# A decoder trunk on one core: which engine makes the low half of every fourth block while the first expert table is read

## The chip, the cores and the metric

The kernel is one program on one core of a Trainium2 chip. The metric is device time in microseconds (us) of that core. Five engines run beside each other, each in the order of its own program, and wait for each other by semaphores: TensorE (PE; its weight loads are shown as PEld), VectorE (DVE), ScalarE (ACT), GpSimd (POOL) and SyncE (SP), whose queue issues nearly all transfers from HBM.

## The reference, cut to what matters

The model has two layers on 256 tokens of 1024 channels, in f32. Each layer has a mixer (four attention or scan groups) and then the channel part, which retrieves experts by product keys. Only the channel part is touched:

```python
q = (t @ w_q).reshape(T, PEER_HEADS, 2, PEER_DKEY // 2)          # 8 heads, two halves of 128
s1 = jnp.einsum('thd,kd->thk', q[:, :, 0], sk1); s2 = jnp.einsum('thd,kd->thk', q[:, :, 1], sk2)
v1, i1 = lax.top_k(s1, 16); v2, i2 = lax.top_k(s2, 16)
cand = (v1[..., :, None] + v2[..., None, :]).reshape(T, PEER_HEADS, 256)
vc, ic = lax.top_k(cand, 16)
expert = take(i1, ic // 16) * 128 + take(i2, ic % 16); gate = softmax(vc)
a = einsum('td,thkd->thk', t, u_tab[expert]); w = gate * gelu(a)
y = einsum('thk,thkd->td', w, v_tab[expert])
```

The kernel gathers nothing. It multiplies all 16384 rows of the first table `u_tab` with all tokens, applies the GELU, weighs the result by a grid of gates that is zero where an expert was not picked, and multiplies with all rows of the second table `v_tab`.

## The kernel before, in words

**Blocks and slots.** All weights come as blocks of 128 x 1024 f32 (512 KB) in one stream, through a ring of four slots (`ring`, `RING` = 4). In the channel part TensorE works in fp32r, and f32 accuracy is kept by splitting each block in two. ScalarE copies it to `split_hi`, rounded to fp32r (`high`, line 688), and the low half is `split_lo` = block - high (`low`, line 471). Both have four slots as well (`SPLIT` = 4), and block n of the stretch uses slot n % 4 of each. For each block TensorE runs 24 matmuls of 128 x 256 (`exact`, lines 1489 to 1491): eight slices of the contraction, each as hi x hi, hi x lo and lo x hi.

**The stretch that the change touches.** In each layer it has `EARLY` = 148 blocks, numbered here from 0: the 16 of the query projection (`PQ`, two for each head), the 128 of the first expert table, and the first four of the second table. Before the change GpSimd makes all 148 low halves, in a loop over four slots (lines 474 to 476), one instruction and one count of `lo_ready` each. Three engines depend on that count. SyncE fetches block n + 4 into the ring slot when low half n is made (`segment`, line 428). TensorE waits for it ahead of each block (lines 1513 and 1523). And ScalarE rounds block n + 4 once TensorE is done with block n: in the projection after it has copied the projection's result (lines 702 and 703), in the table once a pair of blocks is multiplied (`gelus`, lines 710 to 716), followed by the GELU of that pair.

**Projection and scores.** TensorE runs the projection head by head (lines 1510 to 1516): the two blocks of head h, then `keys(h - 1)`, which multiplies the query of the head before with the subkeys. ScalarE copies the scores out (`sc{h}_{i}`, line 706; i is the half of the tokens).

**Picking.** VectorE makes the split of the activations (lines 1076 to 1079), and then picks (lines 1082 to 1120). For i = 0 and 1 it goes through the eight heads: two top-16 of 128 (`max`, `max_index`, `match_replace`), their 256 sums (line 1095), and the top-16 of these. The heads of i = 0 wait for their scores (line 1085), and those of i = 1 follow with no wait. After eight heads come seven short operations on the indices (lines 1103 to 1109), and then for w = 0 and 1 a comparison of 128 x 2048 (line 1114), eight multiplies of 128 x 256 (line 1117) and a sum over 16 (line 1120). The softmax's end (lines 1124 to 1126) waits for ScalarE's exponential, which stands after the first 72 table blocks in ScalarE's program (line 722). TensorE turns the picks ahead of table block 104 (line 1536).

**After the table.** One-hot columns are made by VectorE (line 1137), ScalarE (line 740) and GpSimd (line 482), TensorE makes grids of gates from them (line 1556), and VectorE weighs the GELUs with these. GpSimd's first such step comes after its last low half in program order. Then comes the second table, where VectorE makes the low halves itself (line 1169), with the same instruction that GpSimd has at line 471.

Of the kernel before, what the change touches and what calls it, by code (L numbers as in the profile page):

```python
# [18 lines left out]
F32 = mybir.dt.float32  # L19
# [31 lines left out]
RING = 4  # L51
SPLIT = 4
# [19 lines left out]
EARLY = PQ + KEYS + SPLIT  # L72
LATE = KEYS - SPLIT


# [82 lines left out]
def build(nc, stream, s5w, consts, mixc, small, vec, pos, x_in, out):  # L158
    with ExitStack() as ctx:
# [3 lines left out]
        def sem(name):  # L163
            return ctx.enter_context(nc.semaphore(name))
# [216 lines left out]
        ada_filled = [sem(f"ada_filled{i}") for i in range(2)]  # L381
        hi_ready, lo_ready, h_split = sem("hi_ready"), sem("lo_ready"), sem("h_split")
        vhi_ready, v_ready, v_used = sem("vhi_ready"), sem("v_ready"), sem("v_used")
# [9 lines left out]
        def early_at(l):  # L393

            return mix_at(l) + MIX
# [3 lines left out]
        def _(sp):  # L399
# [26 lines left out]
            for l in range(DEPTH):  # L426
                segment(mix_at(l) + RING, MIX, block_used, l * MIX)
                segment(early_at(l) + RING, EARLY, lo_ready, l * EARLY)
                late = early_at(l) + EARLY
# [22 lines left out]
        def _(pool):  # L452
            gp = nc.gpsimd
            for l in range(DEPTH):
# [19 lines left out]
                with pool.Fori(0, EARLY // SPLIT, 1) as i:  # L474
                    for j in range(SPLIT):
                        low(i, j)
# [296 lines left out]
        def _(dve):  # L773
# [83 lines left out]
            for l in range(DEPTH):  # L857
# [222 lines left out]
                dve.wait_ge(h_split, (l + 1) * KT)  # L1080

                for i in range(TT):
                    for h in range(PH):
                        if i == 0:
                            dve.wait_ge(act_taken, taken_count(l, f"sc{h}_1")[1])
# [27 lines left out]
                    for w in range(2):  # L1113
                        link(v.tensor_tensor(hot3, icf[:, w, :, :].rearrange("p h k -> p (h k)").unsqueeze(2).broadcast_to([P, P, PK]),
                                             iota[:, 0:PK].unsqueeze(1).broadcast_to([P, P, PK]), ALU.is_equal))
                        for h in range(PH):
                            last = v.tensor_tensor(hot[:, h, :, :], hot[:, h, :, :],
                                                   idxf[:, h, w, :].unsqueeze(1).broadcast_to([P, PK, PK]), ALU.mult)
                        link(last)
                        link(v.tensor_reduce(res[:, i, w, :], hot3, AX_X, ALU.add))  # L1120

                for i in range(TT):
                    dve.wait_ge(gate_exp, TT * l + i + 1)
# [4 lines left out]
                    dve.wait_ge(picked, TT * l + i + 1)  # L1128

                dve.wait_ge(pick_ready, TT * (l + 1))  # L1130
                g3 = grid[:, :].rearrange("p (a t) -> p a t", a=KEYS)
# [59 lines left out]
        def _(pe):  # L1191
# [74 lines left out]
            for l in range(DEPTH):  # L1266
# [226 lines left out]
                def times_h(dst, s, first=False):  # L1493
# [6 lines left out]
                    return last  # L1500

                def keys(h):
                    pe.wait_ge(act_taken, taken_count(l, f"pq{h}_1")[1])
# [6 lines left out]
                for h in range(PH + 1):  # L1510
                    for w in range(2):
                        if h < PH:
                            pe.wait_ge(lo_ready, l * EARLY + 2 * h + w + 1)
                            times_h(free_region(l, f"pq{h}_{w}"), (2 * h + w) % SPLIT, first=(h + w == 0)).then_inc(region_filled, 1)
                    if h:
                        keys(h - 1)
# [4 lines left out]
                def expert_rows(i, first_turn):  # L1521
                    for j in range(8):
                        pe.wait_ge(lo_ready, i * 8 + (l * EARLY + PQ + j + 1))
                        if j % 2 == 0 and not first_turn:
# [40 lines left out]
                pe.wait_ge(w_ready, quads * (l + 1))  # L1565
                pe.wait_ge(lo_ready, (l + 1) * EARLY)
                for b4 in range(4):
# [160 lines left out]
```

## Time and profile before

| what | value |
| --- | --- |
| time, median of 3 runs | 2521.72 us (2521.64 to 2522.34) |
| span of the profiled execution, first to last instruction | 2525.9 us |
| mean granted TensorE clock in it | 0.946 |
| busy PE, DVE, ACT, POOL | 2230.9, 1553.5, 1185.2, 1123.5 us |
| read from HBM | 375.46 MB, mean 150 GB/s |
| layer 0, projection and first table | about 347 to 784 us of the span |
| layer 1, the same stretch | about 1579 to 2016 us |

How to read it: the profiled execution gives no second time of its own beside its span, and that span is 4.2 us (0.17%) over the median of the runs. All times of instructions below are of that one execution, from the start of its span. A busy share says how long an engine had an instruction in flight. TensorE's matmuls overlap, so that the count in a window is a better measure of its pace than their durations. An instruction's duration on VectorE or GpSimd includes time in which it was issued but held.

### The profile page before, as it was taken

The page shows a single profiled execution, that of the slowest core. Times are in us where ns is not written, and L with a number is a line of the kernel's source. Part 1 is how long each engine was busy: PE and PEld are TensorE (multiplying, and loading weights), DVE is VectorE, ACT ScalarE, POOL GpSimd, SP SyncE. Part 2 cuts the span into 40 slices and gives each one's busy share as a digit, 9 for nine tenths or more (in the row PEclk, how much of TensorE's full clock was granted, in tenths as well). Part 3 has the DMA queues.
Part 4 walks back from the last instruction along what each step waited for, and adds up shares of the span by engine and source line. Part 5 has one row for each costly group of instructions (what it writes and reads, how often), then busy time and mean ns, then how long its engine had stood idle before and what let it go on. Part 6 is the DMA issues. An engine that isn't in the chain of part 4 may idle for free.

```text
span 2525.9 us, 46629 instructions
## 1 busy us (share of the span) xinstructions
PE 2230.9 (88%) x16556; PEld 2138.3 (85%) x16556; DVE 1553.5 (62%) x2319; ACT 1185.2 (47%) x2092; POOL 1123.5 (44%) x472
## 2 busy tenths in 40 slices
PE   5797789999997589999998967999999956999998
PEld 4686679999996588989997856899999955999998
DVE  7577348993004977888885952699800088555554
ACT  8522434555545743333433232455554476444443
POOL 0002036988886545555550301588988854000000
PEclk9798789999998999999998987999999999999999
DMA  7632144555553036556553312345555500555553
GB/s 264 216 115 78 45 141 134 183 179 187 183 181 102 0 116 218 206 209 224 208 215 120 125 34 92 125 151 190 181 180 181 182 17 0 175 182 182 183 183 108
DMA packets 103456, 378.58 MB, mean 150 GB/s; under 512 B 11489, under 2 KB 11873, under 8 KB 102881
## 3 DMA queue, kind: packets, MB, share of 16 engines
q1 hardware_dynamic: 102672, 373.74, 43.3%
q10 hardware_dynamic: 720, 4.00, 0.4%
q8 instruction: 40, 0.66, 0.1%
q14 instruction: 24, 0.19, 0.0%
HBM read 375.46 MB, written 2.23 MB: 150 GB/s over the span
## 4 chain that ended last, share of the span: by engine, by line
PE 34%; issue 24%; POOL 23%; DVE 12%; DMA 3%; ACT 2%; POOLq 1%; DVEq 1%; SPq 0%; ACTq 0%
POOL split_lo L471 19%; PE bank L1489 7%; PE bank L1490 7%; PE bank L1491 7%; PE bank L1556 3%; PE bank L1278 3%; POOL hots L482 2%; DVE w_lo L1170 2%; DMA ring<-stream 1%; DVE hots L1137 1%; PE bank L1241 1%; DVE split_lo L1169 1%; POOL ada_acc L498 1%; DMA ada_ring<-stream 1%; DVE hots L1135 1%
## 5 line engine op out<-in xcount | busy, mean ns | idle before, releaser
L471 POOL TENSOR_TENSOR split_lo<-ring,split_hi 128x1024 fp32r<-128x1024 f32 x296 | 729.3, 2489 | 246.6 <-ACT split_hi L688 246.3
L1489 PE MATMUL bank<-h_hi,split_hi 128*128 128x256 f32 x2304 | 657.0, 285 | 29.7 <-DVE h_lo L1079 21.3
L1490 PE MATMUL bank<-h_lo,split_hi 128*128 128x256 f32 x2304 | 654.4, 284 | 0.0
L1491 PE MATMUL bank<-h_hi,split_lo 128*128 128x256 f32 x2304 | 654.4, 284 | 0.0
L1489 PE MATMUL bank<-w_hi,split_hi 128*128 128x256 f32 x2048 | 589.4, 288 | 14.2 <-DVE w_lo L1170 14.2
L1490 PE MATMUL bank<-w_lo,split_hi 128*128 128x256 f32 x2048 | 586.8, 287 | 0.0
L1491 PE MATMUL bank<-w_hi,split_lo 128*128 128x256 f32 x2048 | 586.5, 286 | 0.0
L1169 DVE TENSOR_TENSOR split_lo<-ring,split_hi 128x1024 fp32r<-128x1024 f32 x248 | 375.3, 1513 | 251.6 <-ACT w_hi L764 251.6
L1489 PEld LDWEIGHTS bank<-h_hi,split_hi 128*128 128x128 f32 x2304 | 444.5, 193 | 34.7 <-issue 18.6
L763 ACT ACTIVATE split_hi<-ring 128x1024 fp32r<-128x1024 f32 x248 | 262.5, 1059 | 448.9 <-PE bank L1491 416.0
L1491 PEld LDWEIGHTS bank<-h_hi,split_lo 128*128 128x128 f32 x2304 | 444.8, 193 | 0.0
L1490 PEld LDWEIGHTS bank<-h_lo,split_hi 128*128 128x128 f32 x2304 | 444.8, 193 | 0.0
L688 ACT ACTIVATE split_hi<-ring 128x1024 fp32r<-128x1024 f32 x296 | 298.4, 1050 | 274.0 <-PE bank L1491 273.7
L1489 PEld LDWEIGHTS bank<-w_hi,split_hi 128*128 128x128 f32 x2048 | 400.8, 196 | 17.1 <-DVE w_lo L1170 17.1
L1490 PEld LDWEIGHTS bank<-w_lo,split_hi 128*128 128x128 f32 x2048 | 400.8, 196 | 0.1
L1491 PEld LDWEIGHTS bank<-w_hi,split_lo 128*128 128x128 f32 x2048 | 400.6, 196 | 0.0
L1135 DVE TENSOR_TENSOR hots<-K,pick 128x256 f32<-128x256 f32 x64 | 54.1, 846 | 307.4 <-ACT pick L732 224.5
L1556 PE MATMUL bank<-hots 128*128 128x128 f32 x1024 | 137.8, 291 | 105.8 <-POOL hots L482 105.8
L1556 PEld LDWEIGHTS bank<-hots 128*128 128x128 f32 x1024 | 126.5, 202 | 117.1 <-DVE grid L1142 88.3
L1170 DVE TENSOR_TENSOR w_lo<-grid,w_hi 128x256 fp32r<-128x256 f32 x248 | 188.6, 760 | 0.0
L482 POOL TENSOR_TENSOR hots<-hots,pick 128x1024 f32<-128x1024 f32 x64 | 123.3, 1928 | 103.9 <-DVE hots L1137 103.9
L740 ACT ACTIVATE hots<-K,pick 128x128 f32<-128x128 f32 x384 | 119.1, 388 | 56.0 <-PE bank L1556 56.0
(267 smaller groups left out, 2776.9 us busy)
## 6 DMA issues: line engine op xcount, KB each, us to landing
ring<-stream SPq DMA_DIRECT2D x658, 512.0 KB, 3.3
ada_ring<-stream SPq DMA_DIRECT2D x48, 512.0 KB, 4.8
spill<-tables ACTq DMA_DIRECT2D x1, 1152.0 KB, 5.4
tables<-spill ACTq DMA_DIRECT2D x1, 1152.0 KB, 7.2
xT<-x_in SPq DMA_DIRECT2D x1, 1024.0 KB, 10.2
s5raw<-s5w ACTq DMA_DIRECT2D x2, 512.0 KB, 5.7
y_out<-hT SPq DMA_DIRECT2D x1, 1024.0 KB, 3.9
KM<-mixc SPq DMA_DIRECT2D x1, 576.0 KB, 8.3
```

The source lines that it names most:

```text
L471: gp.tensor_tensor(split_lo[:, j, :], ring[:, (e0 + j) % RING, :], split_hi[:, j, :].bitcast(F32), ALU.subtract)\
L482: gp.tensor_tensor(hotA[j], hotA[j], pick[:, 2, bass.ds(i * 16 + 8 * j, 8)].unsqueeze(2).broadcast_to([P, 8, P]), ALU.mult).then_inc(hot_r ...
L688: nc.scalar.activation(split_hi[:, n % SPLIT, :], ring[:, (e0 + n) % RING, :], ACT.Copy).then_inc(hi_ready, 1)
L740: last = nc.scalar.activation(hotB[j][:, t, :], iota, ACT.Abs, scale=-1.0, bias=pick[:, 1, bass.ds(n * 8 + t, 1)])
L763: nc.scalar.activation(split_hi[:, j, :], ring[:, s, :], ACT.Copy)
L1135: v.tensor_tensor(hotB[j][:, 0:2, :], iota.unsqueeze(1).broadcast_to([P, 2, P]), pick[:, 1, bass.ds(n * 8, 2)].unsqueeze(2).broadcast_to([ ...
L1169: v.tensor_tensor(split_lo[:, j, :], ring[:, (late + j) % RING, :], split_hi[:, j, :].bitcast(F32), ALU.subtract)
L1170: v.tensor_tensor(w_lo[:, j, :], grid[:, bass.ds(i * (SPLIT * T) + (SPLIT + j) * T, T)], w_hi[:, j, :].bitcast(F32), ALU.subtract).then_in ...
L1489: mm(dst, hi, x_hi, start=start, stop=False, skip_group_check=not group)
L1490: mm(dst, hi, x_lo, start=False, stop=False, skip_group_check=not group)
L1491: return mm(dst, lo, x_hi, start=False, stop=stop, skip_group_check=not group)
L1556: last = mm(bank[:, j, t * P:t * P + P], hotB[j // 2][:, s, :], hotA[j // 2][:, s, :], start=True, stop=True)
```

## The change

The low half of every block n with n % 4 == 3 moves from GpSimd to VectorE. There are 37 of these in each layer, counted on a new semaphore `lo_made`; GpSimd makes the other 111, counted on `lo_ready` as before. SyncE and TensorE wait for one or the other by the block's number. VectorE's 37 are placed by `next_low()` in its program: block 3 ahead of the picking; in i = 0 blocks 7, 11 and 15 ahead of heads 2, 4 and 6; blocks 19 and 23 right after the comparisons of w = 0 and w = 1; in i = 1 blocks 27, 31, 35 and 39 ahead of heads 0, 2, 4 and 6, and 43 and 47 after its two comparisons; blocks 51 to 87 after the picking, ahead of the softmax's end; blocks 91 to 147 after that. The arithmetic and its operands are the same.

```diff
@@ -71,6 +71,7 @@
 
 EARLY = PQ + KEYS + SPLIT
 LATE = KEYS - SPLIT
+LOWS = EARLY // SPLIT * (SPLIT - 1)
 
 
 REGIONS = [("ss1", "act")]
@@ -379,7 +380,7 @@
         spilled, mixc_in, tables_in = (sem(n) for n in ("spilled", "mixc_in", "tables_in"))
         ada_used, ada_scaled, ada_columns = (sem(n) for n in ("ada_used", "ada_scaled", "ada_columns"))
         ada_filled = [sem(f"ada_filled{i}") for i in range(2)]
-        hi_ready, lo_ready, h_split = sem("hi_ready"), sem("lo_ready"), sem("h_split")
+        hi_ready, lo_ready, lo_made, h_split = sem("hi_ready"), sem("lo_ready"), sem("lo_made"), sem("h_split")
         vhi_ready, v_ready, v_used = sem("vhi_ready"), sem("v_ready"), sem("v_used")
         hot_eq, hot_step, column_ready, turned_picks = (sem(n) for n in ("hot_eq", "hot_step", "column_ready", "turned_picks"))
         spill = nc.dram_tensor("spill", (P, HEADS * (P + T) + 3 * T), F32).ap()
@@ -425,7 +426,13 @@
             segment(RING, ADA, ada_used, 0)
             for l in range(DEPTH):
                 segment(mix_at(l) + RING, MIX, block_used, l * MIX)
-                segment(early_at(l) + RING, EARLY, lo_ready, l * EARLY)
+                with sp.Fori(0, EARLY // SPLIT, 1) as i:
+                    for j in range(SPLIT):
+                        if j == SPLIT - 1:
+                            sp.wait_ge(lo_made, i + (l * (EARLY // SPLIT) + 1))
+                        else:
+                            sp.wait_ge(lo_ready, i * (SPLIT - 1) + (LOWS * l + j + 1))
+                        fetch(i * SPLIT + (early_at(l) + RING + j), (early_at(l) + RING + j) % RING)
                 late = early_at(l) + EARLY
                 if l + 1 == DEPTH:
                     segment(late + RING, LATE - RING, v_ready, l * KEYS + SPLIT)
@@ -472,7 +479,7 @@
                         .then_inc(lo_ready, 1)
 
                 with pool.Fori(0, EARLY // SPLIT, 1) as i:
-                    for j in range(SPLIT):
+                    for j in range(SPLIT - 1):
                         low(i, j)
 
                 q0 = T // 8 * l
@@ -1079,8 +1086,22 @@
                     v.tensor_tensor(h_lo[:, k, :], sq[:, k, :], h_hi[:, k, :].bitcast(F32), ALU.subtract).then_inc(h_split, 1)
                 dve.wait_ge(h_split, (l + 1) * KT)
 
+                e0 = early_at(l)
+                lows_done = [0]
+
+                def next_low():
+
+                    n = SPLIT * lows_done[0] + SPLIT - 1
+                    lows_done[0] += 1
+                    dve.wait_ge(hi_ready, l * EARLY + n + 1)
+                    v.tensor_tensor(split_lo[:, SPLIT - 1, :], ring[:, (e0 + n) % RING, :], split_hi[:, SPLIT - 1, :].bitcast(F32),
+                                    ALU.subtract).then_inc(lo_made, 1)
+
+                next_low()
                 for i in range(TT):
                     for h in range(PH):
+                        if h % 2 == 0 and h + i:
+                            next_low()
                         if i == 0:
                             dve.wait_ge(act_taken, taken_count(l, f"sc{h}_1")[1])
                         for w in range(2):
@@ -1113,12 +1134,15 @@
                     for w in range(2):
                         link(v.tensor_tensor(hot3, icf[:, w, :, :].rearrange("p h k -> p (h k)").unsqueeze(2).broadcast_to([P, P, PK]),
                                              iota[:, 0:PK].unsqueeze(1).broadcast_to([P, P, PK]), ALU.is_equal))
+                        next_low()
                         for h in range(PH):
                             last = v.tensor_tensor(hot[:, h, :, :], hot[:, h, :, :],
                                                    idxf[:, h, w, :].unsqueeze(1).broadcast_to([P, PK, PK]), ALU.mult)
                         link(last)
                         link(v.tensor_reduce(res[:, i, w, :], hot3, AX_X, ALU.add))
 
+                while SPLIT * lows_done[0] < PQ + 72:
+                    next_low()
                 for i in range(TT):
                     dve.wait_ge(gate_exp, TT * l + i + 1)
                     link(v.tensor_reduce(gsum, vc[:, i, :, :], AX_X, ALU.add))
@@ -1127,6 +1151,8 @@
                                     gsum.unsqueeze(2).broadcast_to([P, PH, PK]), ALU.mult).then_inc(picked, 1)
                     dve.wait_ge(picked, TT * l + i + 1)
 
+                while lows_done[0] < EARLY // SPLIT:
+                    next_low()
                 dve.wait_ge(pick_ready, TT * (l + 1))
                 g3 = grid[:, :].rearrange("p (a t) -> p a t", a=KEYS)
 
@@ -1499,6 +1525,13 @@
                         last = exact(dst, hi[:, k, :], lo[:, k, :], h_hi[:, k, :], h_lo[:, k, :], k == 0, k == KT - 1)
                     return last
 
+                def wait_low(n, i=0):
+
+                    if n % SPLIT == SPLIT - 1:
+                        pe.wait_ge(lo_made, i * (8 // SPLIT) + (l * (EARLY // SPLIT) + n // SPLIT + 1))
+                    else:
+                        pe.wait_ge(lo_ready, i * (8 // SPLIT * (SPLIT - 1)) + (LOWS * l + n // SPLIT * (SPLIT - 1) + n % SPLIT + 1))
+
                 def keys(h):
                     pe.wait_ge(act_taken, taken_count(l, f"pq{h}_1")[1])
                     for i in range(TT):
@@ -1510,7 +1543,7 @@
                 for h in range(PH + 1):
                     for w in range(2):
                         if h < PH:
-                            pe.wait_ge(lo_ready, l * EARLY + 2 * h + w + 1)
+                            wait_low(2 * h + w)
                             times_h(free_region(l, f"pq{h}_{w}"), (2 * h + w) % SPLIT, first=(h + w == 0)).then_inc(region_filled, 1)
                     if h:
                         keys(h - 1)
@@ -1520,7 +1553,7 @@
 
                 def expert_rows(i, first_turn):
                     for j in range(8):
-                        pe.wait_ge(lo_ready, i * 8 + (l * EARLY + PQ + j + 1))
+                        wait_low(PQ + j, i)
                         if j % 2 == 0 and not first_turn:
 
                             pe.wait_ge(gelu_done, i * 4 + (pairs + j // 2 - 3))
@@ -1563,7 +1596,8 @@
                         gate_grids(i, j, False)
 
                 pe.wait_ge(w_ready, quads * (l + 1))
-                pe.wait_ge(lo_ready, (l + 1) * EARLY)
+                pe.wait_ge(lo_ready, (l + 1) * LOWS)
+                pe.wait_ge(lo_made, (l + 1) * (EARLY // SPLIT))
                 for b4 in range(4):
                     for hf in range(2):
                         mm(bank[:, 4 + b4, hf * T:hf * T + T], zeros[:, :], xT[:, 0, :], start=(hf == 0), stop=False,
```

## Rows read from the trace of the kernel before

**Rows 1.** The page's busy times, and the chain that ended last, by line.

```profile
PE 2230.9 (88%) x16556; PEld 2138.3 (85%) x16556; DVE 1553.5 (62%) x2319; ACT 1185.2 (47%) x2092; POOL 1123.5 (44%) x472
...
POOL split_lo L471 19%; PE bank L1489 7%; PE bank L1490 7%; PE bank L1491 7%; PE bank L1556 3%; PE bank L1278 3%; POOL hots L482 2%; DVE w_lo L1170 2%; DMA ring<-stream 1%; DVE hots L1137 1%; PE bank L1241 1%; DVE split_lo L1169 1%; POOL ada_acc L498 1%; DMA ada_ring<-stream 1%; DVE hots L1135 1%
```

**Rows 2.** Windows: length; PE, PEld, DVE, ACT, POOL busy us (instructions); clock; DMA share, GB/s.

```profile
460.00:600.00 140.00, 140.00 (x1168) 139.93 (x1167) 125.13 (x237) 76.81 (x85) 124.77 (x49) 1.00 0.54 183
412.97:552.81 139.84, 139.37 (x1162) 139.18 (x1162) 134.54 (x285) 74.14 (x83) 117.41 (x47) 1.00 0.52 175
```

**Rows 3.** Waits from 413 to 784 us: engine, line, releaser: total us, times, longest.

```profile
POOL split_lo L471 <- ACT split_hi L688: 57.5, 46, 8.1
```

**Rows 4.** Timeline of TensorE and GpSimd, end of the table: start, us, what.

```profile
792.92 0.56 PE L1556 MATMUL bank<-hots 128*128 128x128 f32 x1 [8.95 <-POOL hots L482]
...
785.15 4.84 POOL L471 TENSOR_TENSOR split_lo<-ring,split_hi 128x1024 fp32r<-128x1024 f32 x2 [1.00 <-ACT split_hi L688]
```

**Rows 5.** The two kinds of low half, line by line: minimum, median and maximum in ns.

```profile
L471 POOL TENSOR_TENSOR split_lo<-ring,split_hi x296: 2346/2408/4467, 336.5 to 2019.6; 128x1024 fp32r<-128x1024 f32 x148
...
L1169 DVE TENSOR_TENSOR split_lo<-ring,split_hi x248: 1209/1227/3429, 914.5 to 2500.9; 128x1024 fp32r<-128x1024 f32 x124
```

**Rows 6.** Timeline of all engines where the projection begins.

```profile
348.89 2.35 POOL L471 TENSOR_TENSOR split_lo<-ring,split_hi 128x1024 fp32r<-128x1024 f32 x1 [5.38 <-ACT split_hi L688]
...
349.03 2.49 DVE L1079 TENSOR_TENSOR h_lo<-grid,h_hi 128x256 fp32r<-128x256 f32 x1
...
351.57 0.19 PEld L1489 LDWEIGHTS bank<-h_hi,split_hi 128*128 128x128 f32 x1 [2.02 <-DVE h_lo L1079]
```

**Rows 7.** Timeline of VectorE and ScalarE in the projection: heads 0, 1, 2, 6; a copy.

```profile
366.33 0.29 DVE L1089 MAX8 vals<-grid 128x8 f32<-128x128 f32 x1 [12.82 <-ACT grid L531]
...
372.26 0.42 DVE L1102 FIND_INDEX8 icu<-vc,wk 128x8 uint32<-128x256 f32 x1
374.10 0.29 DVE L1089 MAX8 vals<-grid 128x8 f32<-128x128 f32 x1 [1.43 <-ACT grid L531]
...
381.88 0.29 DVE L1089 MAX8 vals<-grid 128x8 f32<-128x128 f32 x1 [1.43 <-ACT grid L531]
...
412.97 0.29 DVE L1089 MAX8 vals<-grid 128x8 f32<-128x128 f32 x1 [1.42 <-ACT grid L531]
...
379.90 0.38 ACT L531 ACTIVATE grid<-bank 128x256 f32<-128x256 f32 x1 [1.55 <-PE bank L1491]
```

**Rows 8.** Windows around gaps of TensorE; columns as in rows 2.

```profile
353.70:357.20 3.50, 3.50 (x18) 3.50 (x19) 0.00 (x0) 1.33 (x2) 1.38 (x1) 0.52 0.07 29
...
784.00:793.00 9.00, 0.08 (x1) 0.11 (x1) 4.54 (x2) 7.67 (x17) 8.00 (x5) 0.68 0.58 204
793.00:796.00 3.00, 3.00 (x14) 3.00 (x15) 0.69 (x1) 0.00 (x0) 1.68 (x1) 0.50 0.00 0
796.00:800.00 4.00, 2.94 (x20) 2.75 (x18) 3.17 (x5) 3.10 (x9) 0.83 (x1) 0.81 0.01 2
```

**Rows 9.** Timeline of VectorE after the eight heads.

```profile
432.79 0.23 DVE L1107 TENSOR_SCALAR icu<-icu 128x128 uint32<-128x128 uint32 x1
...
437.88 2.28 DVE L1114 TENSOR_TENSOR grid<-icf,K 128x2048 f32<-128x2048 f32 x1
440.20 13.69 DVE L1117 TENSOR_TENSOR grid<-grid,idxf 128x256 f32<-128x256 f32 x8
453.92 2.29 DVE L1120 TENSOR_REDUCE res<-grid 128x128 f32<-128x2048 f32 x1
...
626.31 0.29 DVE L1124 TENSOR_REDUCE tiny<-vc 128x8 f32<-128x128 f32 x1 [36.92 <-ACT vc L722]
...
741.29 0.47 DVE L1135 TENSOR_TENSOR hots<-K,pick 128x256 f32<-128x256 f32 x1 [112.25 <-ACT pick L732]
```

**Rows 10.** The eight multiplies' line, all 64: minimum, median and maximum in ns.

```profile
L1117 DVE TENSOR_TENSOR grid<-grid,idxf x64: 410/2569/2635, 440.2 to 1816.5; 128x256 f32<-128x256 f32 x64
```

**Rows 11.** The page's transfers: line, count, KB each, us from issue to landing.

```profile
ring<-stream SPq DMA_DIRECT2D x658, 512.0 KB, 3.3
```

## The prediction, made before the change was run

> **What bounds the kernel now.** I read the page first. TensorE is busy 88% of the span, and yet GpSimd's low halves hold 19% of the chain that ended last, more than any other line [rows 1]. That looks like a bound that the change would relieve. The windows of the table stretch say otherwise: TensorE issued 1168 matmuls in 140 us, 0.120 us each, with no gap, so a block of 24 takes it 2.88 us and four blocks 11.5 us [rows 2]. A low half takes GpSimd 2.41 us [rows 5], so four take 9.6 us, and the waits show the slack from the other side: GpSimd waited 57.5 us for ScalarE's high halves in this stretch, and TensorE has no wait for GpSimd in that list [rows 3]. The chain goes through GpSimd only because it comes just behind TensorE in a closed loop. TensorE's pace is the bound, and GpSimd is exposed only at the end: TensorE stops at about 784.0 us and starts its first grid 8.95 us later, behind GpSimd's last two low halves (785.15 to 789.99 us) and its first one-hot step, line 482 [rows 4].
>
> So little can be won. What can be lost is set by VectorE. It was busy 134.5 of the 139.8 us while it picked [rows 2], and now TensorE needs a low half from it for every fourth block, at fixed places between those picks.
>
> **The low half itself.** VectorE has the same instruction at line 1169: 1.21 us at the least, 1.23 in the median; I take 1.25 with its wait. GpSimd sheds 37 x 2.41 = 89 us in each layer [rows 5]. That is worth nothing, since it was waiting anyway [rows 3].
>
> **The start: 2.0 us won.** GpSimd's low half of block 3 ran from 348.89 to 351.24, and a subtraction on VectorE that takes 0.43 us elsewhere took 2.49 us beside it. TensorE waited 2.02 us for that one [rows 6]. Now VectorE makes block 3 after its split, long before TensorE's turn.
>
> **The projection: three gates.** Block 7 must wait until VectorE has picked heads 0 and 1. A head takes 366.33 to 372.68 = 6.35 us [rows 7]. Block 7 ended at about 379.8 (ScalarE's copy began at 379.90), so it began at 376.9. It could now begin at 374.10 + 6.35 + 1.25 = 381.7: 4.8 us late. After that a gate repeats every four blocks: block 7 itself 2.9, then 2.0 until head 2's scores arrive (379.9 to 381.88), 7.8 until head 3's, as now (374.10 to 381.88), 6.35 for head 3, and 1.25: 20.3 us, where four blocks take 15.55 us now. So blocks 11 and 15 add 4.75 us each. Together 14.3 us.
>
> Each gap also costs clock. After a gap of 2.0 us the granted clock was 0.52 for 3.5 us, half of 2.4 GHz, and 18 matmuls went in that time, where 29 would at 0.120 us: 1.3 us lost. After the 9-us gap it was 0.50 for 3 us and 0.81 for the next 4, some 4.5 us at 1.2 GHz: 2.3 us lost [rows 8]. I take 1.9 for each gate, 5.7 for three. Head 6 of i = 0, which began at 412.97, then begins at 412.97 - 2.0 + 14.3 + 5.7 = 431.0 us.
>
> **The table: VectorE in one run up to block 43.** From head 6 on no score is late, and TensorE gets blocks 19, 23, 27, 31, 35, 39 and 43 only as VectorE comes to them. I sum what it must do up to block 43's low half, each at its uncontended duration [rows 7, 9, 10]: ten heads, 63.5; two sets of seven index operations at about 0.25 (the free one took 0.23), 3.6; three comparisons at 2.28, 6.8; 16 multiplies at 0.41 and two sums at 2.29 with their gaps, 11.8. That makes 85.7 us, and seven low halves add 8.8.
>
> The same work took 139.8 us before (412.97 to 552.81), so 54.1 us of it was held time. The multiplies show its form: 0.41 us at the least, 2.57 in the median, which is the free duration plus most of one of GpSimd's [rows 10]. GpSimd was busy 117.4 us in that window [rows 2], so VectorE lost 0.46 us for each busy microsecond of GpSimd. With TensorE held, GpSimd has only three low halves to make between two gates, 6 x 3 x 2.41 = 43.4 us in all. At the same rate that holds VectorE for 20 us; the bounds are 0 and 43.4. Block 43's low half is ready at 431.0 + 85.7 + 8.8 + 20 = 545.5 us.
>
> The Trainium skill, in "SBUF — State Buffer", section "Who interferes with whom", says that an operation on VectorE with two SBUF inputs shares a port with GpSimd's, that whoever issues first has it for the whole instruction, and that the other blocks fully. By that rule taken at its worst all 43.4 us would be lost, and by it too the move relieves the port by only 1.2 us of each 9.6, since the low half holds it on either engine. Rows 10 agree in the form, not in the worst.
>
> Before the change TensorE began block 43 at about 784.0 - 101 x 2.88 = 493.1 us [rows 2, 4]. It begins 52.4 us later, and 54.3 with one more gap's clock.
>
> **After block 43: nothing.** The next gap of VectorE is eight multiplies, a sum, a comparison and a low half: 9.2 us uncontended, 11.5 allowed. Then come low halves alone, one for every four blocks, each ready to start some 5 us before TensorE wants it. They fill idle time: VectorE sat 36.9 us ahead of the softmax's end and 112.3 ahead of its one-hots [rows 9]. The picks are still early for block 104. If VectorE were held longer at block 47, up to 5 us would come back there; that end goes into the range.
>
> **Queues.** SyncE now waits at every fourth fetch for VectorE, with all later fetches behind it. The freed slot's next block is wanted by ScalarE only after block 4k + 3 and the three behind it are multiplied, 11.5 us, and the ring's transfers land 3.3 us after issue [rows 11]: free. TensorE's divided waits are free too. VectorE's new wait is for ScalarE's high half, with all later picks behind it; at each gate up to block 43 VectorE itself is the late one, so that wait costs nothing, and after it no pick is left to hold.
>
> **The end.** GpSimd has one low half fewer in its tail, -2.4, but VectorE's one-hots for the first grid, made long before until now, come after block 147's low half. I put the two at +0.5 together, bounds -2.4 and +3.
>
> **Sum.** Per layer 54.3 + 0.5 = 54.8 us. Layer 1 repeats layer 0's rows, and nothing overlaps the layers: 2 x 54.8 = 109.6 us. Against the span of 2525.9 that gives 2635.5; the median of the runs stands 4.2 us lower, so I predict 2631 us.
>
> **The rivals.**
> - *VectorE gets the port nearly for itself.* GpSimd's three low halves come while VectorE does `max` and its kin, which held no one, and the gaps cost no clock. Per layer 54.8 - 20 - 7.6 = 27.2: 2576 us. For it: heads run at 6.35 us even beside GpSimd's low halves in the projection. Against it: the multiplies and index operations stand where three low halves are due. Chance 0.08.
> - *VectorE is held by every one of GpSimd's operations.* Per layer 54.8 + 23.4: 2678 us. This is the rule of the Trainium skill cited above, read at its strictest. Against it is the rate of 0.46. Chance 0.09.
> - *Not slower.* VectorE's low halves always come before TensorE asks. The point that decides is the time between two of them: it must stay under 15.5 us in the projection and 11.5 in the table. Then the start's 2.0 us and about 2 us at the end are won in each layer: 2514 us. Against it: two heads and a low half are 12.7 + 1.25 = 14.0 us, over 11.5, and heads 6 and 7 with the index operations, a comparison and a low half 18. I find no row for it beyond a misreading of the program's order. Chance 0.03.
>
> **How the numbers follow.** The likeliest case, near 2631, has 0.80. The range takes in most of the held time's span of -20 to +23 us and the clock's, and leaves the far rivals out: 2600 to 2665. A difference of 0.2%, 5 us, is about what a measurement of this kernel can tell from none. Faster by more has 0.03, within it 0.01, slower 0.96.
>
> **What would show it.** In the profile after, TensorE should wait for VectorE's low half at blocks 7, 11 and 15, about 5 us each, and longest at 19 and 43, some 10 us each, with half clock after each gap; heads 2, 4 and 6 should begin 20 us apart; the eight multiplies should take well under 13.7 us in sum; the windows from about 560 us on should show the old pace of 0.120 us a matmul; the table should end near 838 us. The prediction is wrong if TensorE shows no wait for VectorE there, or if such waits go on after block 51.

## The result, and the profile after

The changed kernel takes 2623.86 us (median of 4 runs, 2620.07 to 2627.51) against 2522.03 us before: a ratio of 1.040, 95% interval 1.0387 to 1.0417. The forecast was 2631, with 2600 to 2665 as its range. The profiled execution has a span of 2621.1 us, 2.8 us under the median. That of the kernel before had a span 4.2 us over its median. So the medians lie 101.8 us apart, and the two traces only 95.2.

The page's busy times, and the chain that ended last, by line:

```profile
PE 2250.0 (86%) x16556; PEld 2156.2 (82%) x16556; DVE 1582.9 (60%) x2393; ACT 1185.5 (45%) x2092; POOL 928.9 (35%) x398
...
PE bank L1515 15%; PE bank L1516 15%; PE bank L1517 15%; PE bank L1589 3%; PE bank L1304 3%; POOL hots L489 2%; PE bank L1504 2%; DVE w_lo L1196 2%; DMA ring<-stream 2%; DVE split_lo L1195 2%; DVE hots L1163 1%; PE bank L1267 1%; DVE split_lo L1097 1%; DMA ada_ring<-stream 1%; POOL ada_ring L503 1%
```

GpSimd's low halves are gone from the chain, where they held 19% [rows 1]. GpSimd is 195 us less busy, and the kernel is slower. The new low half on VectorE has only 1% of the chain. Who reads the shares alone sees a relieved bottleneck; the waits show what took its place. Two rows of the waits from 350 to 850 us (engine, line, releaser: total us, times, longest):

```profile
DVE split_lo L1097 <- ACT split_hi L695: 205.4, 25, 9.6
...
PE bank L1515 <- DVE split_lo L1097: 38.3, 7, 9.4
```

TensorE waits seven times for VectorE's low half. Before, its matmuls waited for no low half in these microseconds. The timeline of TensorE in layer 0 (start, duration, the wait ahead of it) gives all seven. They are the first matmuls of blocks 7, 11, 15, 19, 35, 39 and 43:

```profile
379.14 0.58 PE L1515 MATMUL bank<-h_hi,split_hi 128*128 128x256 f32 x1 [4.92 <-DVE split_lo L1097]
401.92 0.58 PE L1515 MATMUL bank<-h_hi,split_hi 128*128 128x256 f32 x1 [4.92 <-DVE split_lo L1097]
425.01 0.58 PE L1515 MATMUL bank<-h_hi,split_hi 128*128 128x256 f32 x1 [4.92 <-DVE split_lo L1097]
451.20 0.58 PE L1515 MATMUL bank<-h_hi,split_hi 128*128 128x256 f32 x1 [9.38 <-DVE split_lo L1097]
502.57 0.39 PE L1515 MATMUL bank<-h_hi,split_hi 128*128 128x256 f32 x1 [3.15 <-DVE split_lo L1097]
517.65 0.39 PE L1515 MATMUL bank<-h_hi,split_hi 128*128 128x256 f32 x1 [1.82 <-DVE split_lo L1097]
538.56 0.58 PE L1515 MATMUL bank<-h_hi,split_hi 128*128 128x256 f32 x1 [9.14 <-DVE split_lo L1097]
```

Two windows show what lies behind the last of them. The first is TensorE alone (busy us, matmuls, clock, DMA); the second has all engines, columns as in rows 2:

```profile
538.56:546.00 7.44, 7.44 (x41) 0.62 0.64 211
```

```profile
560.00:740.00 180.00, 180.00 (x1503) 180.00 (x1501) 41.97 (x22) 100.43 (x112) 111.80 (x47) 1.00 0.55 182
```

After the gap 41 matmuls went in 7.44 us, where 62 go at 0.120 us: 2.5 us lost to a clock of 0.62. Not every gap cost that: after the one of 1.82 us ahead of block 39 the granted clock was 1.00, and TensorE kept its full pace:

```profile
517.65:525.09 7.44, 7.44 (x62) 1.00 0.61 211
```

From 560 us on it is 0.120 us a matmul again, the pace of before [rows 2], and no gate holds any more. VectorE's timeline gives the places of heads 0, 1, 2, 4 and 6 of i = 0 (line 1110 is line 1089 of before) and of the low halves of blocks 27 and 43:

```profile
363.51 0.29 DVE L1110 MAX8 vals<-grid 128x8 f32<-128x128 f32 x1 [10.64 <-ACT grid L538]
371.35 0.29 DVE L1110 MAX8 vals<-grid 128x8 f32<-128x128 f32 x1 [1.50 <-ACT grid L538]
386.29 0.30 DVE L1110 MAX8 vals<-grid 128x8 f32<-128x128 f32 x1 [7.20 <-ACT grid L538]
409.36 0.29 DVE L1110 MAX8 vals<-grid 128x8 f32<-128x128 f32 x1 [7.49 <-ACT grid L538]
431.49 0.29 DVE L1110 MAX8 vals<-grid 128x8 f32<-128x128 f32 x1 [6.53 <-ACT grid L538]
...
471.27 1.23 DVE L1097 TENSOR_TENSOR split_lo<-ring,split_hi 128x1024 fp32r<-128x1024 f32 x1
...
537.28 1.23 DVE L1097 TENSOR_TENSOR split_lo<-ring,split_hi 128x1024 fp32r<-128x1024 f32 x1
```

The end of the table, TensorE's timeline:

```profile
832.56 0.28 PE L1517 MATMUL bank<-h_hi,split_lo 128*128 128x256 f32 x1
...
841.10 5.50 PE L1589 MATMUL bank<-hots 128*128 128x128 f32 x32 [8.27 <-POOL hots L489]
```

So layer 0's stretch, from TensorE's first block (346.94 before, 347.12 after) to its first grid, takes 494.0 us instead of 446.0. Layer 1's takes 495.6 instead of 446.0. That is 97.6 us, against 95.2 by the spans and 101.8 by the medians.

### The profile page after: what moved, and what is told of

Same layout as the page of the kernel before. It is cut to its first block, busy times and chain, and to the rows that moved or that the text cites. A ratio compares the mean times of both kernels' runs of the same rounds, so it can differ in the third digit from the quotient of the medians.

```text
span 2621.1 us, 46571 instructions
## 1 busy us (share of the span) xinstructions
PE 2250.0 (86%) x16556; PEld 2156.2 (82%) x16556; DVE 1582.9 (60%) x2393; ACT 1185.5 (45%) x2092; POOL 928.9 (35%) x398
## 4 chain that ended last, share of the span: by engine, by line
PE 59%; DVE 22%; issue 6%; POOL 5%; ACT 4%; DMA 3%; DVEq 1%; SPq 0%; ACTq 0%; POOLq 0%
PE bank L1515 15%; PE bank L1516 15%; PE bank L1517 15%; PE bank L1589 3%; PE bank L1304 3%; POOL hots L489 2%; PE bank L1504 2%; DVE w_lo L1196 2%; DMA ring<-stream 2%; DVE split_lo L1195 2%; DVE hots L1163 1%; PE bank L1267 1%; DVE split_lo L1097 1%; DMA ada_ring<-stream 1%; POOL ada_ring L503 1%
## 5 line engine op out<-in xcount | busy, mean ns | idle before, releaser
L1515 PE MATMUL bank<-h_hi,split_hi 128*128 128x256 f32 x2304 | 669.0, 290 | 104.6 <-DVE split_lo L1097 78.6
L478 POOL TENSOR_TENSOR split_lo<-ring,split_hi 128x1024 fp32r<-128x1024 f32 x222 | 538.4, 2442 | 530.5 <-ACT split_hi L695 530.4
L1516 PE MATMUL bank<-h_lo,split_hi 128*128 128x256 f32 x2304 | 664.2, 288 | 0.0
L1517 PE MATMUL bank<-h_hi,split_lo 128*128 128x256 f32 x2304 | 664.0, 288 | 0.0
L1515 PEld LDWEIGHTS bank<-h_hi,split_hi 128*128 128x128 f32 x2304 | 455.3, 198 | 110.8 <-DVE split_lo L1097 81.4
L1195 DVE TENSOR_TENSOR split_lo<-ring,split_hi 128x1024 fp32r<-128x1024 f32 x248 | 385.9, 1556 | 244.3 <-ACT w_hi L771 244.3
L1516 PEld LDWEIGHTS bank<-h_lo,split_hi 128*128 128x128 f32 x2304 | 455.8, 198 | 0.0
L1517 PEld LDWEIGHTS bank<-h_hi,split_lo 128*128 128x128 f32 x2304 | 455.0, 197 | 0.0
L1097 DVE TENSOR_TENSOR split_lo<-ring,split_hi 128x1024 fp32r<-128x1024 f32 x74 | 172.4, 2330 | 412.4 <-ACT split_hi L695 411.7
```

Of the source, the lines that this page charges most:

```text
L478: gp.tensor_tensor(split_lo[:, j, :], ring[:, (e0 + j) % RING, :], split_hi[:, j, :].bitcast(F32), ALU.subtract)\
L1097: v.tensor_tensor(split_lo[:, SPLIT - 1, :], ring[:, (e0 + n) % RING, :], split_hi[:, SPLIT - 1, :].bitcast(F32), ALU.subtract).then_inc(l ...
L1195: v.tensor_tensor(split_lo[:, j, :], ring[:, (late + j) % RING, :], split_hi[:, j, :].bitcast(F32), ALU.subtract)
L1515: mm(dst, hi, x_hi, start=start, stop=False, skip_group_check=not group)
L1516: mm(dst, hi, x_lo, start=False, stop=False, skip_group_check=not group)
L1517: return mm(dst, lo, x_hi, start=False, stop=stop, skip_group_check=not group)
```

## The experiments

The edits are shown shortened, as what they do to the places of VectorE's low halves. Where a part of the low halves stays on GpSimd, the waits of SyncE and TensorE are split to match. Ratios are to the kernel before on the same chip, the changed kernel's being 1.040; the medians of one kernel differ by some us between chips (2522 to 2527 for the kernel before). So each run is also judged by its stretch: the time in its trace from TensorE's first block to its first grid, in layer 0 and layer 1. A stretch comes from one execution, and the two layers of one kernel differ by up to 3.9 us, so differences of a microsecond or two need a wait in the trace to stand on. The rest of the span, where the kernels hardly differ, varies from 1624.6 to 1634.3 us between the traces, and the medians carry that. In us:

| kernel | layer 0 | layer 1 |
| --- | --- | --- |
| before | 446.0 | 446.0 |
| changed | 494.0 | 495.6 |
| 1, from block 16 | 477.5 | 481.4 |
| 2, from block 91 | 445.0 | 445.1 |
| 3, in due time | 445.3 | 444.9 |
| 4, no multiplies | 493.0 | 494.1 |
| 5, block 19 early | 495.3 | 495.4 |
| 6, block 43 early | 491.6 | 491.8 |
| 7, a head less | 491.0 | 491.1 |
| 8, only block 3 | 442.4 | 442.5 |
| 9, blocks 3 and 147 | 439.9 | 440.0 |

**1. GpSimd keeps the projection.**

```diff
-next_low()                                  # block 3
-        if h % 2 == 0 and h + i: next_low()
+        if h % 2 == 0 and i: next_low()     # first one is block 19, after the comparison of w = 0
```

> GpSimd keeps all 16 low halves of the projection (blocks 0 to 15), VectorE makes every fourth from block 19 on, at the same places as in the change. Theory 'gates' (TensorE is held where a low half stands behind unfinished picks in VectorE's program): heads 0 to 6 of i = 0 come as before the change, head 6 near 413 us instead of 431.5, and block 43's low half 107 us later as in the changed kernel, near 520; each layer gains 18.5 us back, so about 2587 us. Theory 'load' (VectorE just has too much to do, place does not matter): 4 of 37 low halves fewer, about 11% of the loss, so about 2613 us.

Measured: 2587.72 us, ratio 1.024 (1.0223 to 1.0257). That is 36 us less than the changed kernel by the medians, as the first theory had it, and 41 by the ratios. The stretches are 16.5 and 14.2 us shorter, 30.7 together, where 37 were expected. Two of the waits that are left in layer 0, at blocks 19 and 43, in TensorE's timeline:

```profile
429.31 0.58 PE L1542 MATMUL bank<-h_hi,split_hi 128*128 128x256 f32 x1 [9.46 <-DVE split_lo L1120]
...
519.21 0.58 PE L1542 MATMUL bank<-h_hi,split_hi 128*128 128x256 f32 x1 [7.49 <-DVE split_lo L1120]
```

What follows: the projection's part is 14 to 20 us in each layer, by one measure or the other, and the table's part stands by itself. This is net of the start's gain, which is given up here: TensorE waits 1.72 us for VectorE's split again, as before the change.

**2. VectorE only from block 91 on, after all its picks.**

```diff
-next_low()  # twelve places ahead of and within the picks, ten right after them
+            # none up to block 87; 15 low halves, blocks 91 to 147, after the softmax's end
```

> VectorE makes every fourth low half from block 91 on, after all its picks; GpSimd makes the first 88 and three of four after. Theory 'gates': no low half stands behind a pick, so no gate at all: 2521 us, give or take 4. Theory 'load or port' (VectorE's low half itself, or its hold on GpSimd, slows the loop): 15 of 37 low halves remain, so up to 40% of the loss, about 2563 us.

Measured: 2523.91 us, ratio 0.9997 (0.9983 to 1.0012). TensorE has no wait for VectorE's low half. So VectorE's low half, and whatever it does to GpSimd, cost nothing that can be measured where nothing stands ahead of it. It wins nothing that can be measured either.

**3. All 37 on VectorE, in due time.**

```diff
+due = start, h0_1, h0_3, h0_5, h0_7, p0, m0_0, w0_1, m0_1, r0_1,      # blocks 3 to 39
+      h1_1, c1_2, h1_4, c1_5, h1_7, p1, m1_0, w1_1, m1_1, r1_1        # blocks 43 to 79
```

Here h0_1 is ahead of head 1 of i = 0, c1_2 in the middle of head 2 of i = 1, p after the index operations, w after the comparison, m after four multiplies and r after the sum.

> The same 37 low halves on VectorE in each layer as in the change, only placed by when TensorE wants them: blocks 7, 11, 15 and 19 ahead of heads 1, 3, 5 and 7 of i = 0 instead of 2, 4, 6 and after, block 23 after the index operations, then one in or after each step of the comparison part, and in i = 1 one for about every one and a half heads. Theory 'gates': the work is the same and only the order differs, so nearly the whole loss goes: about 2518 us, 2508 to 2540. Theory 'load or port': same load, so it stays above 2600 us.

Measured: 2525.66 us, ratio 0.999 (0.9977 to 1.0003). The work moved to VectorE is the same as in the change, and the whole loss is gone. This is the run that settles the cause: the order within VectorE's program, not its load. It doesn't win. The start's 3.0 us are there, and the end's gap is 0.7 us shorter, yet the stretch of layer 0 is only 0.7 us shorter: 3.0 us went elsewhere. Four small waits of TensorE for GpSimd's low halves in the table make 1.9 us of them. Why GpSimd is late there, no run separated. Two of the four (TensorE's waits for GpSimd in layer 0's table from 560 to 600 us, where there were none before):

```profile
PEld bank L1542 <- POOL split_lo L493: 1.4, 2, 1.0
PE bank L1542 <- POOL split_lo L493: 1.0, 2, 0.8
```

**4. The changed kernel without the multiplies.** The 32 multiplies of the comparison part are left out in each layer.

```diff
-for h in range(PH):
-    last = v.tensor_tensor(hot[:, h, :, :], hot[:, h, :, :], idxf[...].broadcast_to(...), ALU.mult)
-link(last)
```

> The changed kernel without the 32 multiplies of the comparison part in each layer (line 1139), so the picked indices are left out of the result. Theory 'gates': only the 16 multiplies ahead of block 43's low half count, which took 2.77 and 7.18 us in two groups; each layer gains 10 us, so about 2604 us. If VectorE's work counted to its end, four groups of 15.5 us would count: about 2593 us. If VectorE did not set the pace: 2624 us, no change.

Measured: 2622.62 us, ratio 1.0373 (1.0356 to 1.039); the span is 2621.4 against 2621.1. Ten microseconds of VectorE's work ahead of block 43 are gone in each layer, and the stretches are only 1.0 and 1.5 us shorter. Neither number of the theory came true; the third, no change, did. VectorE's timeline shows where the ten went. These are the low halves of blocks 23 and 27:

```profile
458.23 2.52 DVE L1097 TENSOR_TENSOR split_lo<-ring,split_hi 128x1024 fp32r<-128x1024 f32 x1 [3.17 <-ACT split_hi L695]
...
469.77 2.52 DVE L1097 TENSOR_TENSOR split_lo<-ring,split_hi 128x1024 fp32r<-128x1024 f32 x1 [6.84 <-ACT split_hi L695]
```

VectorE now waits 3.17 and 6.84 us for ScalarE's high half, the ten microseconds in full, and ends block 27's low half at 472.3, where the changed kernel ended it at 472.5. Block 43's gate opens at 538.46, which is 191.7 us after the stretch's first block, where the changed kernel had 191.4:

```profile
538.46 0.58 PE L1511 MATMUL bank<-h_hi,split_hi 128*128 128x256 f32 x1 [9.14 <-DVE split_lo L1097]
```

The 1.0 us that layer 0 gains lies behind that gate and is clock: 51 matmuls go in the first 7.44 us there and not 41. TensorE's window:

```profile
538.46:545.90 7.44, 7.44 (x51) 0.80 0.65 211
```

After block 19's gate, TensorE must multiply five blocks, 19 to 23, before ScalarE can round block 27 into the slot of block 23, and VectorE's multiplies happened to fill just that time. Work ahead of a gate counts only where VectorE is later than this loop.

**5. Block 19 early.**

```diff
+        if i == 0 and h == 7: next_low()    # block 19, ahead of head 7
-        next_low()                          # after the comparison i = 0, w = 0
```

> The changed kernel with block 19's low half ahead of head 7 of i = 0 instead of after the first comparison, all else in place. Theory 'one run' (what VectorE does up to block 43 sets the end, and the waits before it are only TensorE's share of that time): TensorE's 9.4 us of waiting at block 19 go and come back at later gates, so no change, 2624 us. Rival 'sum of waits' (each gate costs what TensorE waits there, and its clock): 9.4 + 1.9 us less in each layer, about 2601 us.

Measured: 2627.22 us, ratio 1.0408 (1.0393 to 1.0423). TensorE's 9.4 us of waiting at block 19 are gone, and nothing is won. Block 19's low half in VectorE's timeline, then block 23's wait in TensorE's:

```profile
436.99 1.23 DVE L1120 TENSOR_TENSOR split_lo<-ring,split_hi 128x1024 fp32r<-128x1024 f32 x1
```

```profile
464.53 0.58 PE L1542 MATMUL bank<-h_hi,split_hi 128*128 128x256 f32 x1 [12.08 <-DVE split_lo L1120]
```

TensorE runs ahead and waits 12.08 us at block 23 instead, block 43's low half ends at 539.9, and the stretches stay at 495.3 and 495.4 us. The waits are not prices to be added up; the rival falls.

**6. Block 43 early, and 47 and 51 one place forward.**

```diff
+        if i == 1 and h == 7: next_low()    # block 43, ahead of head 7; 47 and 51 after the comparisons
```

> The changed kernel with block 43's low half ahead of head 7 of i = 1, and 47 and 51 after the two comparisons of i = 1 (one place earlier each). Theory 'one run': the last gate is what counts; VectorE comes to block 43 at about 525, TensorE wants it at 529, so the wait of 9.1 us and the clock behind it go: 11 us less in each layer, about 2602 us. Rival 'port or load': the load is the same, so less than half of that.

Measured: 2613.31 us, ratio 1.0345 (1.033 to 1.036). By the ratios that is 14 us less than the changed kernel and not 22, and the stretches are only 2.4 and 3.8 us shorter, not 11. The stretches fit the rival's number, less than half; its reason, the load, is not what the waits show. VectorE's timeline has the low half of block 43, TensorE's the waits at blocks 39, 47 and 55:

```profile
523.13 2.52 DVE L1120 TENSOR_TENSOR split_lo<-ring,split_hi 128x1024 fp32r<-128x1024 f32 x1 [0.32 <-ACT split_hi L713]
```

```profile
516.60 0.58 PE L1542 MATMUL bank<-h_hi,split_hi 128*128 128x256 f32 x1 [4.12 <-DVE split_lo L1120]
...
543.32 0.58 PE L1542 MATMUL bank<-h_hi,split_hi 128*128 128x256 f32 x1 [2.18 <-DVE split_lo L1120]
...
569.93 0.38 PE L1542 MATMUL bank<-h_hi,split_hi 128*128 128x256 f32 x1 [1.82 <-DVE split_lo L1120]
```

TensorE no longer waits at block 43. The gate moves on to blocks 47 and 55, with 2.18 and 1.82 us; behind each of them 49 matmuls go in 7.44 us at a granted clock of 0.77, so 1.6 us more are lost each time. The theory's number stopped at block 43 and missed that. In the changed kernel the next gate was nearly as late: block 47's low half ended at 549.2 (546.19 + 2.99, in VectorE's timeline), and TensorE wanted it at 538.56 + 11.5 + 2.5 of clock = 552.6, just 3.4 us later:

```profile
546.19 2.99 DVE L1097 TENSOR_TENSOR split_lo<-ring,split_hi 128x1024 fp32r<-128x1024 f32 x1 [0.36 <-ACT split_hi L695]
```

**7. The changed kernel without head 7 of i = 1.** That head's picks are left out; a copy of 16 values per token stands in their place.

```diff
+if i == 1 and h == PH - 1:
+    link(v.tensor_copy(vc[:, i, h, :], vc[:, i, h - 1, :]))
+    continue
```

> The changed kernel without the picking of head 7 of i = 1 in each layer (6.35 us of VectorE; a copy of 16 values stands in its place, so that head's picks are left out of the result). Theory 'one run, but only where VectorE is the late one': that head stands right ahead of block 43's gate, where TensorE waited 9.1 us, so each layer gains nearly all of 6.35 us: 12 to 13 us less than the changed kernel, a ratio to before of about 1.035. The multiplies left out before, 10 us of VectorE's work ahead of block 27, gained nothing, since ScalarE's high half was not there earlier. Rival 'VectorE's work in the picks never sets the pace': again no change, ratio 1.040.

Measured: 2615.84 us, ratio 1.0358 (1.0335 to 1.0382), which takes in the expected 1.035 and leaves out the rival's 1.040. The stretches are 3.0 and 4.5 us shorter, 0.47 and 0.71 of the 6.35 that were taken out. Block 43's low half in VectorE's timeline, and block 47's wait in TensorE's:

```profile
527.58 1.23 DVE L1097 TENSOR_TENSOR split_lo<-ring,split_hi 128x1024 fp32r<-128x1024 f32 x1
```

```profile
546.80 0.58 PE L1518 MATMUL bank<-h_hi,split_hi 128*128 128x256 f32 x1 [6.17 <-DVE split_lo L1097]
```

Block 43's low half ends at 528.8 instead of 538.5, and TensorE has no wait there. But it waits 6.17 us at block 47. That block begins at 546.80, 200.6 us after the stretch's first block, where the changed kernel had 205.5: 4.9 us earlier. Then it pays for the gap, with 46 matmuls in 7.44 us where 62 would go, 1.9 us:

```profile
546.80:554.24 7.44, 7.44 (x46) 0.71 0.66 211
```

4.9 - 1.9 = 3.0 us is what layer 0 shows. So the gate does follow VectorE's work there, which 4's ten microseconds did not, but the reserve to the next gate is only 3.4 us, which the expectation had left out. That experiments 4 and 7 differ rests on the traces; their ratios' intervals overlap.

**8. Only block 3 on VectorE.**

```diff
+next_low()  # block 3, once, after the split of the activations; GpSimd makes the other 147
```

> Only block 3 of each layer goes to VectorE; all other low halves stay on GpSimd. Theory 'port at the start': VectorE's subtraction of 2.49 us is free of GpSimd's low half, TensorE does not wait 2.0 us and the half clock behind that wait goes too; the first head begins about 2.8 us earlier, as in the changed kernel, in each layer: 5 us less than before. Rival: the time is won at the start and lost again before the table ends, so no difference.

Measured: 2517.63 us against 2525.41, ratio 0.9968 (0.9956 to 0.9981). The start's gain holds to the end: 442.4 us from the first block to the first grid of layer 0, against 446.0.

**9. Block 3 and block 147 on VectorE.**

```diff
+next_low()        # block 3, as in experiment 8
...
 one_hots(0, 0)
+next_low()        # block 147; GpSimd makes the other 146
 dve.wait_ge(gelu_done, KEYS // 2 * (l + 1))
```

> VectorE makes the low half of block 3 and of block 147 only, the latter right after the first one-hots, which are made as early as before the change. Theory 'gates': both stand where VectorE has nothing else to do. Start: 2.8 us less in each layer. End: GpSimd's tail is one low half shorter, so its first one-hot step begins 2.4 us earlier. Together about 10 us less than before, up to 0.4%. Rival: the second one-hots come 1.3 us later and the stage is paced by VectorE, so only the start's 5 us show.

Measured: 2511.81 us, ratio 0.9944 (0.9932 to 0.9957). This beats both kernels. TensorE's gap at the end of layer 0's table:

```profile
788.28 5.76 PE L1619 MATMUL bank<-hots 128*128 128x128 f32 x32 [6.45 <-POOL hots L508]
```

The gap is 6.45 us where it was 8.95 [rows 4]: the 2.4 us of one low half on GpSimd, as expected. The stretches are 6.1 and 6.0 us shorter than before, so the rival, the start's gain alone, is out.

## Why the prediction was right

The sign, the size and the place of the loss were right. The number came closer than the working. A growth of 109.6 us was predicted. The traces, from which it was worked out, show 95.2, and the medians 101.8. So the miss is 14 us by the working and 7 in the time, and the half that is missing is luck: the trace before happened to lie above its median, the one after below. The table sets each term beside what layer 0 shows, in us:

| term | predicted | measured |
| --- | --- | --- |
| start | -2.0 | -3.0 (first block to head 0: 19.4, now 16.4) |
| three gates in the projection, with clock | +20.0 | +21.3 (head 0 to head 6: 46.6, now 68.0) |
| head 6 to block 43's low half, less TensorE's 80.1 | +34.4 | +26.9 (107.0) |
| clock after block 43 and the rest of the table | +1.9 | +3.4 (294.3 against 290.9) |
| end | +0.5 | -0.7 (8.95, now 8.27) |
| sum | 54.8 | 47.9 |

**The projection.** Right: TensorE waited 4.92 us three times, where 4.75 to 4.8 was forecast. Experiment 1 takes out this term together with the start's: 16.5 + 3.0 = 19.5 us in layer 0 and 14.2 + 3.0 = 17.2 in layer 1, near the 21.3 of the table and under it. "Heads 2, 4 and 6 should begin 20 us apart" left out the clock that the sum had: they are 23.1 and 22.1 apart, where 20.3 + 1.9 gives 22.2.

**The half clock.** Right in kind, but not "after each gap". It cost 2.5 us after block 43's gap of 9.14 us, where 1.9 was forecast, about 1.6 after block 35's of 3.15, and nothing after block 39's of 1.82; in experiment 6 a gap of the same 1.82 us cost 1.6. What decides between the two, no run shows. The last 0.9 us of that row of the table has no cause assigned.

**VectorE's run up to block 43.** The held time was mis-sized, and that is nearly the whole error. The forecast was 85.7 + 8.8 + 20 = 114.5 us. Measured were 431.49 to 538.51 = 107.0, so 12.5 us held and not 20. Both factors were off. The window has all engines, columns as in rows 2:

```profile
431.49:538.51 107.02, 83.10 (x656) 82.09 (x655) 101.69 (x293) 43.87 (x49) 52.04 (x20) 0.92 0.36 123
```

GpSimd was busy 52.0 us with 20 low halves, not 43.4 with 18, and VectorE lost 0.24 us for each of these, not 0.46. The old rate came from a stretch in which GpSimd hardly rested, 117.4 of 139.8 us. Now much of its work falls beside `max` and its kin, whose mean in this window is 0.29 us and was 0.30 before, so they are not held. The multiplies show both cases (eight each, in VectorE's timeline, at blocks 19 and 23):

```profile
451.06 2.77 DVE L1139 TENSOR_TENSOR grid<-grid,idxf 128x256 f32<-128x256 f32 x8
...
461.74 7.18 DVE L1139 TENSOR_TENSOR grid<-grid,idxf 128x256 f32<-128x256 f32 x8
```

Right behind the gate GpSimd has nothing to do, and eight multiplies take 2.77 us. One group later it works again and they take 7.18. Before they took 13.69 [rows 9].

**A step that was wrong without harm.** "VectorE in one run up to block 43" took every microsecond ahead of block 43 as counting, and TensorE as getting each of seven blocks only from VectorE. It waited at 19, 35, 39 and 43, and not at 23, 27 and 31. VectorE was indeed never idle there, but experiment 4 shows that its stretch between blocks 19 and 27 was no later than TensorE's and ScalarE's loop. For the same reason the first rival would have come out too low, though no run shows it: with no held time, part of the 12.5 us would only have turned into VectorE's waiting. Experiment 5 supports the other half of the step: TensorE's waits do not add up, and only the last late gate sets the end. Experiments 6 and 7 add that gates follow each other closely there, so that mending the last one alone gives little.

**The rivals.** "Not slower" named the condition that decides, under 15.5 and 11.5 us between two low halves. The change doesn't meet it. Experiment 3 spreads the same work so that TensorE never waits for VectorE, and lands on the time of before. That every operation of GpSimd holds VectorE in full is refuted by the rate of 0.24.

**After block 43.** Right: no wait after it, and 0.120 us a matmul. The table ended at 832.8 us, where 838 was forecast. VectorE's low half there takes 2.59 us in the median of all 74, twice its 1.22, since it waits for GpSimd's; that is hidden, as forecast.

## What to carry to other kernels

Handing every n-th piece of a stream to an engine with a long program of its own puts that engine's order into the stream's loop. Before counting its busy share, write down when each piece is wanted and what stands ahead of it: here 14 us of two heads and a low half stood where 11.5 were allowed. Place such pieces by due time, or give the helper only those that come when it is idle; two low halves in each layer were worth more (0.6% faster) than 37 (4% slower). And to find what counts, look for the last late wait and for the reserve of the next one, not for the sum of the waits.

## What the runs showed that I had not expected

Taking 10 us of VectorE's work out of a stretch in which it was never idle changed the stretches by 1.0 and 1.5 us only (experiment 4), since the loop over TensorE and ScalarE was just as late. The start's gain was larger than the wait that it removes: TensorE waited 2.02 us [rows 6], and head 0 comes 3.0 us earlier in the changed kernel and 3.6 in experiment 8 (15.8 us after the first block instead of 19.4). The rest fits the 1.3 us that the half clock behind that wait cost [rows 8], which no run separated. The clock differs even with no gap: in the first 8 us of the stretch 49 matmuls went in experiment 8, at a granted clock of 0.78, and 44 in the changed kernel, at 0.62, which is the 0.6 us between them.
